# Expert result rows stored by an indirect DMA from GpSimd in place of a plain DMA from SyncE

## The edit

The store moves from SyncE's plain DMA to an indirect DMA that GpSimd issues, with a row index `yidx`; where the row is padding, 1048576 is added to the index, which puts it out of bounds, and the row is not written. `ys_d` is int32 to the compiler, of the same bytes. SyncE's loads of the first four `xo` tiles no longer stand behind the stores; they wait for tile 86.

```diff
+                yr_i, yr = T4("yr_i", [128, NTS], I32), T4("yr", [128, NTS])
...
+                    dve.tensor_copy(out=yr[:], in_=yr_i[:]).then_inc(*rt.up())
...
+                    dve.tensor_tensor(out=yr[:], in0=yr[:], in1=xv[:], op=ALU.add).then_inc(*rt.up())
                     after()
                     dve.tensor_copy(out=widx[:], in_=wa[:]).then_inc(*rt.up())
+                    dve.tensor_copy(out=yidx[:], in_=yr[:]).then_inc(*rt.up())
...
+                    pool.iota(yr_i[:], pattern=[[128, NTS]], base=0, channel_multiplier=1).then_inc(*io.up())
...
                             if n + LANES < NTS:
                                 load_x(n + LANES)
                                 load_w(n + LANES)
+                            i = tile(n)
+                            pool.wait_ge(*B.empty(("y0", n)))
+                            pool.wait_ge(*B.empty(("y1", n)))
+                            pool.indirect_dma_start(out=ys_d[:, :], out_offset=bass.IndirectOffsetOnAxis(ap=yidx[:, i:i + 1], axis=0),
+                                                    in_=yt[n % 5][:].bitcast(I32), in_offset=None, bounds_check=reg_ys, oob_is_err=False).then_inc(*d_y[n % 5].up(16))
+                    for s in d_y:
+                        pool.wait_ge(*s.all())
...
                 def p5_sp():
-                    for n, st in order:
-                        if st == 3:
-                            i = tile(n)
-                            sp.wait_ge(*B.empty(("y0", n)))
-                            sp.wait_ge(*B.empty(("y1", n)))
-                            sp.dma_start(out=ys_d[i * 128:(i + 1) * 128, :], in_=yt[n % 5][:]).then_inc(*d_y[n % 5].up(16))
                     for t in range(4):
+                        if t == 0:
+                            sp.wait_ge(*B.full(("y1", NTS - 10)))
                         sp.dma_start(out=xo[t][:], in_=out_d[rows(t), :]).then_inc(*d_xo[t].up(16))
-                    for s in d_y:
-                        sp.wait_ge(*s.all())
```

More of the change, by code:

```diff
@@ L193, in build_program @@
     xs_d = nc.dram_tensor("xs_s", [32 * SEQ_MAX, D // 2], I32).ap()
-    ys_d = nc.dram_tensor("ys_s", [NPOS, D], F32).ap()
+    ys_d = nc.dram_tensor("ys_s", [NPOS, D], I32).ap()
     kc_d = nc.dram_tensor("kc_s", [128, 2048], BF16).ap()
@@ L1308, in build_program @@
         widx, xidx = sb("widx", [128, NTS], I32, p36), sb("xidx", [128, NTS], I32, p36)
+        yidx = sb("yidx", [128, NTS], I32, p36)
         goh = sb("goh", [128, NT, 4], F32, p36)
@@ L1734, in p4_dve @@
                     last = run[(NT // 4 - 1) % 2]
-                    dve.wait_ge(*io(1))
+                    dve.wait_ge(*io(2))
                     dve.tensor_copy(out=pidx[:], in_=pidx_i[:]).then_inc(*rt.up())
+                    dve.tensor_copy(out=yr[:], in_=yr_i[:]).then_inc(*rt.up())
                     dve.tensor_tensor(out=n_e[:], in0=last[:, 4, :], in1=EOFF, op=ALU.subtract).then_inc(*rt.up())
@@ L1831, in phase5 @@
                 m32, pd = sb("m_m32", [128, NT, 32], F32, ps), sb("m_pd", [128, 2, NT], F32, ps)
-                d_w, d_x, d_y = sigs.soft("w_in", LANES), sigs.soft("rows_in", NX), sigs.new("y_out", 5)
+                d_w, d_x, d_y = sigs.soft("w_in", LANES), sigs.soft("rows_in", NX), sigs.soft("y_out", 5)
                 silu, xz, wt = sigs.new("silu"), sigs.new("rows_zero"), sigs.new("weights")
@@ L1842, in p5_pool @@
                 def p5_pool():
-                    reg_ew, reg_xs = pool.to_reg(32 * 128 - 1), pool.to_reg(32 * SEQ_MAX - 1)
+                    reg_ew, reg_xs, reg_ys = pool.to_reg(32 * 128 - 1), pool.to_reg(32 * SEQ_MAX - 1), pool.to_reg(NPOS - 1)
                     def load_w(n):
@@ L2038, in p6_pool @@
                         for k, (yy, dy) in enumerate(((y1, d_y1), (y2, d_y2))):
-                            pool.indirect_dma_start(out=yy[b][:], out_offset=None, in_=ys_d[:, :],
+                            pool.indirect_dma_start(out=yy[b][:].bitcast(I32), out_offset=None, in_=ys_d[:, :],
                                                     in_offset=bass.IndirectOffsetOnAxis(ap=pos12[:, k, t:t + 1], axis=0),
```

## What the kernel has to compute

```python
# hr: 4096 x 1024 of one core; top_idx: 2 experts of each row, gate: their weights
a = jnp.einsum('sd,edf->sef', hr, w_gate)     # 1024 -> 256
u = jnp.einsum('sd,edf->sef', hr, w_up)
act = jax.nn.silu(a) * u * gate[:, :, None].astype(hr.dtype)
return jnp.einsum('sef,efd->sd', act, w_down) # 256 -> 1024
...
x = x + hierarchical_moe(hm, ...)
```

## Where the time went without the edit

| | before |
|---|---|
| time, median of 3 runs | 2677.76 us (2670.86 to 2687.9) |
| profiled execution, its own time | 2670.42 us |
| its span, slowest core | 2668.8 us |
| spans of the 8 cores | 2643.2 to 2668.8 us |
| busy TensorE / VectorE / ScalarE / GpSimd | 68% / 45% / 44% / 34% |
| DMA, mean over the span | 157 GB/s |

### One profiled run, no edit

The page is one execution under the profiler, slowest core; times in us unless marked ns, Lnnn a source line. Parts: engine busy times, 40 slices in busy tenths (PEclk is TensorE's granted clock), DMA queues, the critical chain, the costliest instruction groups (busy, mean ns, idle before and its releaser), DMA issues.

```text
span 2668.8 us, 45956 instructions; the slowest of 8 cores (2643.2 to 2668.8 us)
## 1 busy us (share of the span) xinstructions
PE 1821.4 (68%) x12561; PEld 1046.2 (39%) x12561; DVE 1189.4 (45%) x3320; ACT 1176.7 (44%) x2411; POOL 899.9 (34%) x994
## 2 busy tenths in 40 slices
PE   1277777777669999999487877787725787786000
PEld 0134343334335555555154554554512344343000
DVE  3566666666543221111165665666632322232434
ACT  1255555555545677777143443343303444443000
POOL 2455666666510000000022233232314434442432
PEclk9698888889889999999798998888857989898555
DMA  9643434343278453421623651552428878878999
GB/s 234 190 101 100 96 100 96 99 101 97 46 216 216 126 124 85 106 76 43 147 57 78 135 132 59 127 136 71 118 64 281 272 260 288 280 272 258 318 326 337
DMA packets 137716, 418.23 MB, mean 157 GB/s; under 512 B 26230, under 2 KB 51446, under 8 KB 131712
## 3 DMA queue, kind: packets, MB, share of 16 engines
q0 software_dynamic: 57152, 191.44, 30.1%
q1 hardware_dynamic: 66496, 173.51, 20.0%
q10 hardware_dynamic: 13824, 50.34, 5.0%
HBM read 447.16 MB, written 185.60 MB: 237 GB/s over the span
## 4 chain that ended last, share of the span: by engine, by line
PE 36%; DMA 19%; DVE 16%; issue 12%; ACT 7%; POOL 6%; POOLq 1%; ACTq 1%; SPq 1%; DVEq 1%; PEldq 0%
DMA s_xrow<-xs_s,s_xidx 9%; PE bank L1194 5%; PE bank L1219 5%; DMA s_y<-ys_s,s_pos 4%; PE bank L1180 4%; PE bank L1181 4%; PE bank L1904 3%; PE bank L1501 3%; PE bank L648 3%; PE bank L1456 2%; PE bank L1919 1%; DVE s_qc_b L1624 1%; DMA tab_s<-s_tb_m 1%; PE bank L1515 1%; DVE s_junk3d L1613 1%
## 5 line engine op out<-in xcount | busy, mean ns | idle before, releaser
L1231 ACT ACTIVATE s_PTt<-bank,s_rsk 128x512 bf16<-128x512 f32 (+1 forms) x576 | 354.0, 651 | 154.6 <-DVE s_x2t L1280 79.6
L648 PE MATMUL bank<-s_w_all,s_xT 128*128 128x512 bf16 (+1 forms) x1280 | 323.2, 413 | 25.5 <-ACT s_xT L736 20.7
L1194 PE MATMUL bank<-s_Vaug,s_PTt 128*128 128x129 bf16 x2112 | 220.4, 221 | 25.9 <-ACT s_PTt L1231 25.1
L1180 PE MATMUL bank<-s_QT,s_KTn 128*128 128x512 bf16 (+1 forms) x576 | 209.3, 363 | 19.6 <-DVE s_KTr L1056 19.5
L1194 PEld LDWEIGHTS bank<-s_Vaug,s_PTt 128*128 128x128 bf16 x2112 | 162.3, 98 | 146.6 <-issue 42.4
L648 PEld LDWEIGHTS bank<-s_w_all,s_xT 128*128 128x128 bf16 x1280 | 132.0, 106 | 202.2 <-issue 98.0
L1904 PE MATMUL bank<-s_wall,s_XsT 128*128 128x512 bf16 x768 | 207.2, 419 | 0.0
L2002 DVE TENSOR_TENSOR s_hid<-bank,s_sa 128x256 bf16<-128x256 f32 x96 | 40.7, 424 | 323.4 <-ACT s_sa L1935 323.4
L1849 POOL DMA_INDIRECT s_wall<-ewb_all,s_widx x96 | 95.6, 995 | 213.3 <-PE bank L1919 207.0
L1930 ACT COPY s_XsT<-bank 128x1024 bf16<-128x1024 bf16 x96 | 97.2, 1012 | 155.9 <-PE bank L1896 152.1
L1456 PE MATMUL bank<-s_cw_q,s_hcT 128*128 128x512 bf16 x512 | 146.3, 450 | 11.4 <-DVE s_rq L1585 9.3
(11 more groups left out here) (339 smaller groups left out, 4070.3 us busy)
## 6 DMA issues: line engine op xcount, KB each, us to landing
ys_s<-s_yt SPq DMA_DIRECT2D x96, 512.0 KB, 7.1
s_xt<-x SPq DMA_DIRECT2D x32, 512.0 KB, 3.4
ewb_all<-ew_g POOLq DMA_DIRECT2D x32, 512.0 KB, 6.8
ewb_all<-ew_u POOLq DMA_DIRECT2D x32, 512.0 KB, 7.3
ewb_all<-ew_d POOLq DMA_DIRECT2D x32, 512.0 KB, 6.9
s_x2t<-x SPq DMA_DIRECT2D x32, 512.0 KB, 4.9
x_s<-s_x2t ACTq DMA_DIRECT2D x32, 512.0 KB, 7.2
s_x3t<-x_s SPq DMA_DIRECT2D x32, 512.0 KB, 5.9
```

The lines of the kernel that those rows point to most:

```text
L648: mm = pe.matmul(B[key][:, 0:n], lhsT=xT[b][:, c, :], rhs=w_all[:, c, a:a + n], start=(c == 0), stop=(c == 7))
L1180: pe.matmul(sv, lhsT=KTn[:, h, ks], rhs=q[:, r0:4, h, :], start=True, stop=False)
L1194: mm = pe.matmul(B[key][:, 0:129], lhsT=pt[:, (s - r0) * 128:(s - r0 + 1) * 128], rhs=Vaug[:, j, h, :], start=(j == 0), stop=(j == 4 * i + s))
L1231: act.activation(out=PTt[m % 4][:, 0:n], in_=B[key][:, 0:n], func=AF.Exp, scale=rsk[:, j, h:h + 1]).then_inc(*B.empties(key))
```

## Timing with the edit

Slower: a run takes 2.2% more time than it did.

The kernel became slower: 2758.66 us median of 4 runs (2720.53 to 2788.98) against 2674.31 us (2667.56 to 2687.9); the ratio of undisturbed runs is 1.0215, 95% interval 1.0164 to 1.0265. The forecast was 2657 us, range 2622 to 2698.

The account below looks back on a forecast made before the run. The prediction took the expert stage as bound mostly by DMA work queued ahead of the row gathers; its terms, -32 + 10 + 4 - 2 = -20 us, led to a forecast of 2657 us, range 2622 to 2698.

Parts of the forecast that it names:

- The stage is bound mostly by DMA work queued ahead of the row gathers: Expert stage, 96 tiles: TensorE stops 35 times, 120.3 us in all, for gathered rows that land 10.8 us after issue.
- Of 43 us of DMA work 32 us come back: Expert stage: 4096 padding rows, 16.8 MB, no longer stored free 43 us of all 16 engines; 32 us of it saved.
- The longer GpSimd round: Expert stage: 1.3 us more issue work a tile makes GpSimd's round 3.6 us, gathers leave later; 10 us lost.
- the shared queue: Expert stage: stores sit in the gathers' queue instead of beside it; 4 us lost.
- Sum -20 us: Whole kernel: -32 + 10 + 4 - 2 = -20 us, the net gain forecast.
- the 2 us for the earlier `xo` loads: Last stage: loading four xo tiles earlier saves 2 us.
- The strongest way to the other side: Expert stage: 1.3 us in each of 35 row waits, no dropped bytes back: 46 us, some 2720 us; slower by over 1%: 0.23.

## Review

### Why the prediction was wrong

The main cause of the slowdown: the change adds a third indirect DMA that GpSimd issues for each tile, where there were two, and with three a tile TensorE's semaphore signals reach the engines that wait for them up to 11 us late on the four cores of one die. Those cores' spans grow by 53 us (2664.8 to 2717.6, the latter from two executions; two more of the same kernel had 2705 us), the other die's shrink by 8 us (2660.0 to 2652.4), and the metric is the slowest core. Shown by: an indirect store that writes nothing, added to the kernel before, 1.0197; an indirect gather that reads nothing, added likewise, 1.0165; the store as a plain DMA at the same place in GpSimd's program, 1.0027; the indirect store kept but the row gather made plain (on other rows), 0.9931. So it is the third indirect issue, not its direction, not its bytes, not the dropped rows (with every row stored 1.0215, as with dropping). Whether its count or the time that GpSimd spends on it matters is not separated: GpSimd was busy 190 us in the stage before, some 250 us with two indirect issues and a plain one a tile, some 290 us with three. Why TensorE's signals are held while others pass, and why on one die, was not found.

Point by point:

- *The stage is bound mostly by DMA work queued ahead of the row gathers.* Half right. On the unaffected core 1 the queues' share fell from 82.8% to 71.2%, and the stage hardly changed its length, 444 us before and 435 after. TensorE's wait for rows stayed, 69.3 us in 350 us against 68.3, because GpSimd, busy 71 to 74 us of 100 in place of 42 to 48, now issues them later: the gather of tile n + 7 starts 4.5 us (median) after the down product of tile n, before the change 2.0 us.
- *Of 43 us of DMA work 32 us come back.* Right in size where the signals are prompt: storing all rows against dropping the padding is 2685.9 against 2652.4 us on the unaffected half, 33 us. On the affected half the same two kernels are 2 us apart (2720.0 against 2717.6), within what its executions differ by: there the waits are for late signals, 89.5 us of ScalarE's on one core against 11.9 us before.
- *The longer GpSimd round costs 10 us, the shared queue 4 us.* Too small: with every row still stored, the move cost the unaffected half 26 us (2660.0 to 2685.9). As a plain store at the same place it cost 3 us (11 us on the other half), so the shared queue is cheap and the indirect form is not. Its longer issue, 1.01 us against 0.58, is not all of that: an indirect store that writes nothing, added to the kernel before, cost the unaffected half 8 us, so some 15 of the 26 us are explained by neither. The Trainium skill, "DMA: Bandwidth & Descriptors", section "Queues, rings and completion order", says that a DMA engine goes round-robin between the queue rows it has work for, a packet at a time; by that, stores put into the gathers' own queue lose their separate turn. The plain store shows how little that mattered here, ratio 1.0027.
- *Sum -20 us.* On the unaffected half -8 us (+26 - 33, rounded). The 2 us for the earlier `xo` loads were not measured apart. The sum had no term for what a signal costs on the way, and that is the step that failed: the forecast took all eight cores for alike and every semaphore for prompt. The trace of before had it in small: on cores 4 to 7, 31 to 63 of some 420 signals late, up to 4.1 us, 11.9 us of "remote" waits of ScalarE on core 4. I read only core 2, which has none.
- *The strongest way to the other side: the late GpSimd puts 1.3 us into each of 35 waits, 2720 us.* Its time is near what was measured, by luck, the mechanism was not: with 1.3 us more of GpSimd a tile and no change to the stores, the unaffected half grew by 8 us, not 46.

### What to carry to other kernels

Count the indirect DMAs that GpSimd issues per round, not only their 1.0 us and their bytes: here a third per 4.7 us tile cost 2%, even when it moved nothing, while a plain DMA from the same engine cost 0.3%, within the noise. Whether the 2% stays in an execution of which nothing is recorded, no run here tells. Read the waits of one core of each die before forecasting an eight-core kernel; waits whose releaser is unknown, or a consumer that is idle though its product is done, are the sign. Saving bytes with an indirect store paid here only where another indirect issue went: with the row gather made plain too (on other rows) the change gave 0.9931.

### What the runs showed of the hardware

- TensorE's signals can be held for up to 14.5 us and released some 0.04 us apart, on the cores of one die alone: cores 4 to 7 on the chip of the first runs and in the trace of before, cores 0 to 3 on another. It came in phase 5 in all eight traces, at three indirect issues a tile 169 to 283 late signals a core, at two 0 to 97; the step is far from proportional to the issues.
- The same cores are those whose traces lack records of DMA landings: 11,712 to 12,620 in place of 15,403 to 15,589 with the change. They lack fewer where few signals are late: 13,413 to 13,965 are left in the kernel before and 13,750 to 14,499 with the store as a plain DMA of GpSimd. The Trainium skill, "NOTIFIC — the notification-queue block", section "7.1 Overflow: three behaviours, one of which stalls the engine", says that the block's internal pipeline holds back its producers rather than lose a record inside the block. Records are missing here all the same. Whether records crowd out the signals, and whether an execution that takes none would show the hold-up, no run here tells.
- A 4 KB row dropped by an out-of-bounds index still leaves a packet of 4 bytes on a DMA engine, 9 ns (median) against 159 ns for a row that is stored: on core 0 GpSimd's queue has 5632 more such packets in the expert stage with the change, 4096 for the dropped rows and 1536 for the completions of 96 stores, which SyncE's queue carried before. Dropped rows of 512 bytes share packets: in the kernel with indirect stores that write nothing, 12,288 of them left 1536 packets of 32 bytes.
